# A block's routing rewritten: 32-row passes for the shift, the choice in all groups at once, and another order of updates and waits

## The diff under test

- DVE updates x[0] and x[1] before any column, and the columns are spread over the blocks in another order: three ahead of x[2], three of x[3], two of x[4], two of x[5], three of x[6], three of x[7]. Five small instructions ahead of them mark which row of a group of four is a high, a low, a root or a shift row.
- The raw products of chunks 0 to 3 all stand in block 5; the diagonal matrices are made one step later on ACT.
- Roots and shift are split into high and low parts that lie in the four rows of a 32-row group; the shift is added by 32-row fp32r products. For that ACT copies the shift twice instead of once and the roots twice instead of four times, and DVE combines each pair with one instruction.
- Diagonal products of tile 2 (chunks 0 to 3) stand before the wait for x[7], the shift of tile 2 before the choice, unread products in two waits of PE.
- The choice of the first and second expert is made in all four groups at once, beside that of the group, and masked by the group afterwards.
- DVE makes the number of rounds and the first expert's one-hot right behind PE's counts, ahead of the gates; the slots' table is made in the middle of the first gather; the gather uses two other banks; the slots' product at the end of the loop goes.

```diff
-        act.activation(shift_rows[:].rearrange("q (k p) -> q k p", k=KC), shift_read[:].rearrange("q (p k) -> q k p", k=KC),
-                       ACT.Copy).then_inc(shift_done, 1)
-    split_and_square(sa, 6, 0, KC - AHEAD, 1, 0, 2, {3: gain_diagonals, 6: shift_by_chunks})
+        act.wait_ge(rows_known, ROW_STEPS)
+        by_chunks = shift_read[:].rearrange("q (p k) -> q k p", k=KC)
+        act.activation(e_hi[:], by_chunks, ACT.Copy).then_inc(shift_done, 1)
+        act.activation(shift_rows[:].rearrange("q (k p) -> q k p", k=KC), by_chunks, ACT.Copy, scale=shift_lo_row)\
+           .then_inc(shift_done, 1)
+    split_and_square(sa, 6, 0, KC - AHEAD, 1, 0, 2, {4: gain_diagonals, 6: shift_by_chunks})
...
-    for t in range(NT):
-        act.activation(std_of[:, t], std, ACT.Copy, scale=C("pick", t * P, 1)).then_inc(std_split, 1)
+    act.activation(std_parts[:, 0], std, ACT.Copy).then_inc(std_hi_done, 1)
+    act.activation(rstd, std, ACT.Copy, scale=std_lo_row).then_inc(std_hi_done, 1)
     act.activation(scrap[:, 1:2], ones[:, 0:1], ACT.Exp)
...
-            if m == 4 and k == 3:
+            if m == 5 and k == 3:
...
-                for j in range(3):
+                for j in range(4):
...
-                of_raw(m - 1)
+                if m >= 5:
+                    of_raw(m - 1)
...
+    pe.wait_ge(x_new, KC - 1)
+    for k in range(KC // 2):
+        turn_scaled(k, 2)
     pe.wait_ge(x_new, KC)
     logits(KC - 1)
     rms_sum(1, KC - 1)
     for t in range(2):
         turn_scaled(KC - 1, t)
-    for k in range(KC // 2):
+    for k in range(KC // 2, KC - 2):
         turn_scaled(k, 2)
...
-    for k in range(KC // 2, KC):
+    for k in range(KC - 2, KC):
         turn_scaled(k, 2)
-    pe.wait_ge(shift_done, 1)
+    pe.wait_ge(row_parts, KC + 2)
...
-        pe.wait_ge(std_split, t + 1)
+        rows = slice(32 * t, 32 * (t + 1))
         for b in range(2):
-            last = pe.matmul(ps[:, turned_at(t) + b], std_of[:, t], shift_rows[:, b * T:(b + 1) * T], start=False,
+            last = pe.matmul(ps[:, turned_at(t) + b], std_parts[rows, 1], e_lo[rows, b * NT:(b + 1) * NT], start=False,
                              stop=True, skip_group_check=True)
         last.then_inc(h_turned, 1)
     add_shift(0)
     add_shift(1)
+    add_shift(2)
+    pe.wait_ge(rstd_done, 2)
+    unread(1, SSQ)
     pe.wait_ge(h_tok_done, 1)
     for k in range(KC // 2):
...
-    add_shift(2)
     for k in range(KC // 2, KC):
         turn_scaled(k, 3)
     add_shift(3)
+    unread(2, SSQ)
     def slots_of(made):
...
-        pe.wait_ge(h_tok_done, NT)
-        pe.wait_ge(onehot_done, r * 3 + 3)
-        pe.wait_ge(e_lo_done, n + 1)
+        pe.wait_ge(onehot_done, r * 3 + 1)
+        pe.wait_ge(y_evicted, n + 1)
         for b in range(2):
             for t in range(NT):
+                if b == 0:
+                    pe.wait_ge(h_tok_done, max(t + 1, 3))
                 for j in range(KC // 2):
...
+            if b == 0:
+                slots_of(r * 3 + 3)
...
-        slots_of(r * 3 + 6)
...
-    for m in range(KC):
-        c = m + AHEAD
-        if SLOTS <= c < 2 * SLOTS:
-            sa.split_lo(dve, 6, c)
-        for n in range(3 if m < 2 else 2):
-            if m < 7:
-                late_column(6 + LAM_STEPSS // 2 + n + (3 * m if m < 2 else 2 * m + 2))
-        if m == 3:
-            dve.wait_ge(bias_mm, 1)
-            dve.tensor_tensor(router_c, ps[:, 0, 0:NG + NE], PR("router_b"), ALU.add).then_inc(wr_step, 1)
...
+    def projected(m):
         sa.multiplied(dve, 6, m)
...
+    projected(0)
+    projected(1)
+    late_columns(0, 3)
+    sa.split_lo(dve, 6, 4)
+    projected(2)
+    late_columns(3, 3)
+    sa.split_lo(dve, 6, 5)
...
+    projected(3)
+    late_columns(6, 2)
+    dve.wait_ge(late_done, 3 * KC)
+    dve.scalar_tensor_tensor(out=scale2[:], in0=mod[:, 4 * KC:5 * KC], scalar=1.0, in1=PR("norm_ffn"),
+                             op0=ALU.add, op1=ALU.mult).then_inc(mod_done, 1)
+    dve.wait_ge(mod_done, KC + 1)
+    dve.tensor_tensor(w_r[:], w_r[:], scale2[:].unsqueeze(2).broadcast_to([P, KC, NG + NE]), ALU.mult)\
+       .then_inc(wr_step, 1)
+    sa.split_lo(dve, 6, 6)
+    projected(4)
+    late_columns(8, 2)
+    sa.split_lo(dve, 6, 7)
+    projected(5)
+    late_columns(10, 3)
+    projected(6)
+    late_columns(13, 3)
+    dve.wait_ge(shift_done, 2)
+    dve.wait_ge(gain_diag_done, KC)
+    dve.scalar_tensor_tensor(out=e_lo[:].rearrange("p k c -> p (k c)"),
+                             in0=e_hi[:].bitcast(F32).rearrange("p k c -> p (k c)"), scalar=with_hi[:, 1:2],
+                             in1=shift_rows[:], op0=ALU.mult, op1=ALU.add).then_inc(row_parts, 1)
+    projected(7)
     dve.sem_inc(sm.lo_done, RING)
...
     dve.tensor_scalar(iota_r[:], C("iota"), 1.0, None, ALU.add).then_inc(iota_done, 1)
+    dve.wait_ge(std_hi_done, 32 + 2)
+    dve.scalar_tensor_tensor(out=std_parts[:, 1], in0=std_parts[:, 0].bitcast(F32), scalar=with_hi[:, 0:1], in1=rstd,
+                             op0=ALU.mult, op1=ALU.add).then_inc(row_parts, 1)
...
-    first_max(lg[:, :, 0:NG], r4[:, 0], r44[:, 2], r4[:, 1], group)
-    dve.tensor_tensor(r44[:, 0], lg[:, :, 0:NG], over(r4[:, 0], 2, T4), ALU.subtract).then_inc(route_sel, 1)
...
-    link(dve.tensor_tensor(r16[:, 0].rearrange("p t (g e) -> p t g e", g=NG),
-                           lg[:, :, NG:].rearrange("p t (g e) -> p t g e", g=NG), over(group, 3, G4), ALU.mult))
-    link(dve.tensor_reduce(out=r44[:, 4], in_=r16[:, 0].rearrange("p t (g e) -> p t e g", g=NG), axis=AX.X,
-                           op=ALU.add))
-    first_max(r44[:, 4], r4[:, 4], r44[:, 2], r4[:, 5], choice1)
-    link(dve.scalar_tensor_tensor(out=r44[:, 5], in0=choice1, scalar=-BIG, in1=r44[:, 4], op0=ALU.mult, op1=ALU.add))
-    first_max(r44[:, 5], r4[:, 6], r44[:, 2], r4[:, 7], choice2)
-    dve.tensor_tensor(r4[:, 8], r4[:, 6], r4[:, 4], ALU.subtract).then_inc(route_sel, 1)
-    for n, choice in ((1, choice1), (2, choice2)):
-        link(dve.tensor_tensor(r16[:, n].rearrange("p t (g e) -> p t g e", g=NG), over(group, 3, G4),
-                               over(choice, 2, G4), ALU.mult))
...
+    dve.tensor_reduce(out=tops, in_=all_lg, axis=AX.X, op=ALU.max).then_inc(route, 1)
+    step_a = steps[0] + 1
+    steps[0] = step_a
+    step_g = step(dve.tensor_reduce(out=group_top, in_=group_lg, axis=AX.X, op=ALU.max))
+    dve.wait_ge(route, step_a)
+    step_a = step(dve.tensor_tensor(by_group(key), all_lg, over(tops, 3, G4), ALU.is_equal))
...
+    dve.wait_ge(route, step_a)
+    step_a = step(dve.scalar_tensor_tensor(out=by_group(rest), in0=by_group(choice1), scalar=-BIG, in1=all_lg, op0=ALU.mult,
+                                           op1=ALU.add))
+    dve.tensor_tensor(r44[:, 0], group_lg, over(group_top, 2, T4), ALU.subtract).then_inc(route_sel, 1)
+    dve.wait_ge(route, step_a)
+    step_a = step(dve.tensor_reduce(out=tops2, in_=by_group(rest), axis=AX.X, op=ALU.max))
+    step_g = step(dve.tensor_tensor(by_group(choice1), by_group(choice1), over(group, 3, G4), ALU.mult))
...
+    link(dve.tensor_tensor(by_four(choice2), by_four(key), each(key_max), ALU.is_equal))
+    link(dve.tensor_tensor(by_group(choice2), by_group(choice2), over(group, 3, G4), ALU.mult))
     dve.tensor_tensor(r16[:, 0], r16[:, 1], r16[:, 2], ALU.add).then_inc(route_sel, 1)
...
+    dve.wait_ge(router_mm, 2)
+    step_a = step(dve.tensor_reduce(out=rounds_f[:, 0:1], in_=ps[:, RB, NT * NE:(NT + 1) * NE], axis=AX.X, op=ALU.max))
...
+    dve.tensor_copy(rounds[:], rounds_f[:, 3:4]).then_inc(rounds_done, 1)
...
+    dve.wait_ge(iota_done, 1)
+    first_wanted()
...
-    link(dve.tensor_reduce(out=rounds_f[:, 0:1], in_=ps[:, RB, NT * NE:(NT + 1) * NE], axis=AX.X, op=ALU.max))
...
-    dve.tensor_copy(rounds[:], rounds_f[:, 3:4]).then_inc(rounds_done, 1)
-    first_wanted()
...
+        sm.split_lo(dve, base, 0)
+        dve.wait_ge(first_hi, r + 2)
+        dve.tensor_tensor(e_lo[:, 0:KC // 2].rearrange("p k c -> p (k c)"), ps[:, FIRST],
+                          e_hi[:, 0:KC // 2].bitcast(F32).rearrange("p k c -> p (k c)"), ALU.subtract).then_inc(first_lo, 1)
```

More of the change, by code:

```diff
@@ L1129, in spread, with unread @@
                 last.then_inc(done, 1)
[L1131 removed]
+            def unread(n, bank=2):
                 for _ in range(n):
[L1133 removed]
+                    pe.matmul(ps[:, bank], C("ident"), const[:, 0:T], start=True, stop=True, skip_group_check=True)
             def rms_sums(n, src=None, first=0):
@@ new lines, in by_four, with each @@
+            def by_four(values):
+                return values.rearrange("p t (g e) -> p (t g) e", g=NG)
+            def each(values):
+                return over(values.rearrange("p t g -> p (t g)"), 2, [P, NT * NG, 4])
+            group, group_top, group_key, group_max = r44[:, 3], r4[:, 0], r44[:, 2], r4[:, 1]
+            tops, tops2, key_max = r44[:, 4], r44[:, 6], r44[:, 5]
+            key, choice1, choice2 = r16[:, 0], r16[:, 1], r16[:, 2]
```

(41 more changed lines are left out.)

103 lines of the change are left out of this document (49 added, 54 removed).

## The computation

```python
sh1, sc1, g1, sh2, sc2, g2 = jnp.split(silu(c) @ ada_w + ada_b, 6, axis=-1)
x = x + g1[:, None, :] * diff_attention(modulate(rmsnorm(x, norm_mix), sh1, sc1), ...)
h = modulate(rmsnorm(x, norm_ffn), sh2, sc2)          # h * (1 + sc2) + sh2
g_logits = t @ w_rg + b_rg                            # 4 groups; t = h, 512 x 1024
g_idx = jnp.argmax(g_logits, axis=-1)
g_w = take(softmax(g_logits), g_idx)
e_logits = einsum('td,dge->tge', t, w_re) + b_re      # 4 experts in each group
e_sel = e_logits of the chosen group
top_v, top_i = lax.top_k(e_sel, 2)
gates = onehot(g_idx) * g_w * onehot(top_i) * softmax(top_v)   # 512 x 16
y = sum over the experts of (silu(t @ w_gate) * (t @ w_up) * gate) @ w_down
x = x + g2[:, None, :] * y
```

## Where the time went without the edit

| | |
|---|---|
| median of 3 runs | 1767.26 us (1767.09 to 1768.18) |
| the profiled execution | 1764.14 us, span 1762.3 us |
| PE busy | 1717.6 us, 97% of the span |
| DVE, ACT, POOL busy | 1188.6, 895.9, 247.1 us |
| granted clock of TensorE | 1.000 |

### Its profile

How to read it: one execution, slowest core, us unless ns; L and a number is a source line. 1 busy time by engine, 2 the same in 40 slices (tenths; PEclk the granted TensorE clock), 3 DMA queues, 4 the chain that set the end, 5 groups by cost and what they waited for, 6 DMA issues and landing times.

```text
span 1762.3 us, 25738 instructions
## 1 busy us (share of the span) xinstructions
PE 1717.6 (97%) x8556; PEld 1354.0 (77%) x8556; DVE 1188.6 (67%) x1816; ACT 895.9 (51%) x1322; POOL 247.1 (14%) x232
## 2 busy tenths in 40 slices
PE   6999989999999999999999999999999999999999
PEld 5777767788888877667788888887775888888887
DVE  6777775798989883555677777225797577777422
ACT  4466652688888744664444444114665344444310
POOL 0000000224343200011000000001895100000000
PEclk9999999999999999999999999999999999999999
DMA  9833213999999832112233333331662323333331
GB/s 394 311 96 96 72 62 131 368 367 387 384 386 382 333 111 76 60 61 60 84 95 95 95 97 101 118 100 52 164 156 66 96 92 99 95 95 95 120 95 60
DMA packets 79860, 273.66 MB, mean 155 GB/s; under 512 B 11244, under 2 KB 11500, under 8 KB 78512
## 3 DMA queue, kind: packets, MB, share of 16 engines
q1 hardware_dynamic: 75040, 264.61, 44.1%
q0 software_dynamic: 4464, 7.60, 1.1%
q10 hardware_dynamic: 288, 0.54, 0.1%
HBM read 256.02 MB, written 16.80 MB: 155 GB/s over the span
## 4 chain that ended last, share of the span: by engine, by line
PE 88%; DVE 4%; ACT 3%; DMA 2%; issue 1%; POOL 0%; SPq 0%; DVEq 0%; ACTq 0%; POOLq 0%
PE ps L1156 20%; PE ps L1158 20%; PE ps L1157 20%; PE ps L1424 3%; PE ps L1426 3%; PE ps L1425 3%; PE ps L1218 2%; PE ps L1446 2%; PE ps L1444 2%; PE ps L1445 2%; PE ps L1239 1%; DMA raw<-in_w_a 1%; PE ps L1805 1%; PE ps L1177 1%; PE ps L1179 1%
## 5 line engine op out<-in xcount | busy, mean ns | idle before, releaser
L1156 PE MATMUL ps<-h_hi,w_hi 128*128 128x512 f32 x1120 | 445.1, 397 | 2.1 <-DVEq L2459 1.2
L1158 PE MATMUL ps<-h_hi,w_lo 128*128 128x512 f32 x1120 | 436.7, 390 | 0.0
L1157 PE MATMUL ps<-h_lo,w_hi 128*128 128x512 f32 x1120 | 436.3, 390 | 0.0
L142 DVE TENSOR_TENSOR w_lo<-raw,w_hi 128x1024 fp32r<-128x1024 f32 x212 | 276.3, 1304 | 170.9 <-ACT w_hi L137 170.6
L137 ACT ACTIVATE w_hi<-raw 128x1024 fp32r<-128x1024 f32 x212 | 222.1, 1049 | 176.2 <-PE ps L1158 156.4
L1156 PEld LDWEIGHTS ps<-h_hi,w_hi 128*128 128x128 f32 x1120 | 210.3, 188 | 71.8 <-issue 28.6
L1158 PEld LDWEIGHTS ps<-h_hi,w_lo 128*128 128x128 f32 x1120 | 210.2, 188 | 44.9
L1157 PEld LDWEIGHTS ps<-h_lo,w_hi 128*128 128x128 f32 x1120 | 210.4, 188 | 41.5 <-issue 0.5
L182 DVE TENSOR_TENSOR w_lo<-ring,w_hi 128x1024 fp32r<-128x1024 f32 x128 | 149.7, 1221 | 25.5 <-ACT w_hi L178 25.4
L1019 ACT ACTIVATE tmp<-ps,param 128x512 f32<-128x512 f32 x88 | 68.7, 780 | 185.6 <-DVE ps L2425 185.6
L2433 DVE SCALAR_TENSOR_TENSOR tmp<-ps,param,tmp 128x511 f32<-128x511 f32 (+1 forms) x176 | 131.8, 749 | 17.6 <-DVE tmp L2433 3.1
(11 more groups left out here) (384 smaller groups left out, 2791.1 us busy)
## 6 DMA issues: line engine op xcount, KB each, us to landing
ring<-in_w_m SPq DMA_DIRECT2D x192, 512.0 KB, 6.5
raw<-in_w_b SPq DMA_DIRECT2D x180, 512.0 KB, 3.5
raw<-in_w_a SPq DMA_DIRECT2D x32, 512.0 KB, 3.9
ada_late<-in_ada_b SPq DMA_DIRECT2D x32, 512.0 KB, 4.7
ada<-in_ada_a SPq DMA_DIRECT2D x8, 1024.0 KB, 21.0
shifted<-glu SPq DMA_DIRECT2D x24, 260.0 KB, 4.9
y_dram<-o SPq DMA_DIRECT2D x8, 512.0 KB, 9.3
y_tok<-y_dram SPq DMA_DIRECT2D x8, 512.0 KB, 7.7
```

The source lines that it names most:

```text
L142: dve.tensor_tensor(self.lo[:, s, :], self.raw[:, s, :], self.hi[:, s, :].bitcast(F32), ALU.subtract).then_inc(self.lo_done, 1)
L1156: pe.matmul(dst, hi, a_hi, start=first, stop=False, skip_group_check=True)
L1157: pe.matmul(dst, hi, a_lo, start=False, stop=False, skip_group_check=True)
L1158: return pe.matmul(dst, lo, a_hi, start=False, stop=last, skip_group_check=True)
```

## On the chip

The edit hardly moved the run time (+0.17%).

Over 20 runs each, the changed kernel takes 1771.43 us (median; 1766.75 to 1776.51) and the kernel before 1767.55 (1766.28 to 1774.62). The ratio is 1.0017, 95% interval 1.0009 to 1.0025. That counts as the same, at its slow end: the interval leaves 1 out, but 0.17% is less than the 0.2% that a measurement of this kernel can tell. The forecast was 1768.9 and 1762.5 to 1771.8. The runs of the changed kernel lie in two groups, 8 between 1766.8 and 1769.0 (mean granted clock 0.996 to 0.997) and 12 between 1771.3 and 1776.5 (0.989 to 0.995), and the profiled execution (1773.18, span 1771.4, clock 0.993) is of the second while that of before (1764.14) had 1.000, so the two profiles are 9.0 us apart where the medians are 3.9.

The account below looks back on a forecast made before the run. TensorE, busy 97% of the span, was taken to bound the kernel. Terms +3.65 (stall), +2.2 (half clock) and -4.2 (routing) gave +1.65 on 1764.1, so 1765.8; the median, 3.1 above, 1768.9, range 1762.5 to 1771.8.

Parts of the forecast that it names:

- L: Start of the last logits, 307.98 us before; column blocks of the output projection lie before it, the routing after it.
- the stall: In block 7 before the last logits, PE waits 5.4 us for x[6]'s square behind the late shift read: +3.65 us.
- The half clock behind it: After PE's 5.4 us idle before x[6]'s sum, products run at 1.2 GHz: 2.2 us lost, bounds 0 and 4.4.
- After L: Routing from last logits to first expert product: 19.65 us instead of 23.8, so -4.2, bounds -2.3 and -4.7.
- the two on the path: Two of the shift's eight 32-row passes in the routing delay PE, 0.45 us together, bound 1.8.
- My case: Idle wait before x[6]'s sum, half clock and shorter routing together: +1.65 us, median 1768.9; chance 0.47.
- the other two terms: PE's wait before x[6]'s sum, +3.65 us, and the shorter routing, -4.2 us.
- rival (a): PE's wait before x[6]'s sum comes but the clock stays: -0.55 us, 1766.7; chance 0.30.
- rival (b): No wait before x[6]'s sum, the shift's read lands in time: -6.0 us, 1761.3; chance 0.10.
- (c): The weight stream binds the experts, so the routing's 4.2 us is given back: 1770.9 to 1773.1; chance 0.07.
- (d): Routing hardly shortened, about -1 us in place of -4.2: 1772.1 with the half clock; chance 0.06.
- "nothing" for the slots' pass removed at the end of the loop: At the experts' end, removing the slots' product (1.1 us) gains nothing, as it lies beside a later-ending DVE sum.
- the 3.1 between median and profiled execution of before: Added to the profiled-execution forecast of 1765.8 us to give the median of the runs, 1768.9.

Follow-up runs that it names:

- the execution without half clock: Profiled execution of the changed kernel with 5 unread products ahead of x[6]'s sum: 1763.63 us; the median of its runs is 1769.43, ratio 1.0014.
- the pauses filled: Changed kernel with the shift stored and read early and 2 unread products each at the second expert and the experts' end: 1759.00 us, ratio 0.9949.
- the early store: Changed kernel, but SP stores the shift behind adaLN column load 23 and reads it behind load 27, not behind load 31: 1763.52 us, ratio 0.9979.
- an edit of two lines: Changed kernel with columns 26 and 27 moved ahead of x[5] on DVE, SP's order unchanged: 1762.95 us, ratio 0.9970.

## Review

### Why the prediction held, and where it did not

**Before L, the stall: right.** Forecast and measured: store 294.2 and 293.89, read 298.55 and 298.17, ACT at the copies 301.85 and 301.86, PE standing 5.4 and 5.42, the sum +3.65 and +3.39.

**The half clock behind it: right in kind, too small.** The term was 2.2 (bounds 0 and 4.4); it measured 3.62, L at +7.01 for +5.85 (in two other executions, behind 4.78 and 3.54 us of idle time, 2.43 and 2.90). The pauses that kept the clock in the earlier trace rows were shorter and could not decide it. The Trainium skill, "TensorE: Matmul & The Clock Gate" (Why this matters for your kernels), which the prediction cited, has it that an idle gap brings half clock, and the rows of the stall agree: three profiled executions with it open fell (5.42, 4.78 and 3.54 idle), three with it filled did not.

**After L: right where the clock holds.** 19.65 forecast, 19.49 measured (22.81 in the two executions of this routing whose clock fell, a loss that the prediction doesn't have). The reciprocal at +2.69 (+2.75), the choice 3.10 long (3.1), the counts at +6.83 (+6.9), the cast at +8.94 (+9.0), the gather at +11.51 (+11.4), 2.57 behind the cast. The shift's six passes of 32 rows took 0.74 together, as long as the two of the fourth tile (0.73). So the six are under the 0.23 each that I took, and the two on the path, which I put at 0.45, are above it.

**The sum.** My case put the first expert product at +1.65, it came at +2.70; the half clock is 1.42 of the difference, less 0.37 that the other two terms gave back. The other mechanisms have their prices confirmed: rival (a), the stall with the clock kept, was -0.55, and the execution without half clock gave -0.5; rival (b), no stall, was -6.0, and gave -6.33 at the experts and 1759.0 with the pauses filled. (c) and (d) were wrong: what is won before the experts is kept through them, and the routing is 4.3 shorter.

**What failed is "nothing" for the slots' pass removed at the end of the loop.** It does lie beside DVE's sum, as I wrote, so the turnings start at the same time; but it also split PE's idle time into 0.58 and 0.42. Without it the 2.09 in one piece brought half clock in three of the five executions that left it open and did not have POOL and DVE collide ahead of it (1.66 us in the changed kernel), and in none of the five such executions with the pass or a fill; these are small counts. The pause of 2.67, a row of before that kept its clock, fell in five of eight when open and in none of six when filled: I read one execution as a rule.

**The median.** I carried the 3.1 between median and profiled execution of before over to the changed kernel as it stood. The new kernel's median lies 2.5 above that forecast, and that it is still inside the range, by 0.4, is in part luck: the sum was for the profiled execution, 1765.8, and that one took 1773.18, with 2.83, 1.66 and 1.6 us of half clock behind the first expert product of which the prediction has nothing. That the median rises because the new kernel has more places to lose the clock is likely, not shown: filling these places with the late store left it where it was.

Open: why the fills gain 4.5 us with the early store and nothing with the late one; what brings the stretch 60 to 70 us behind the experts' end, with PE busy ahead of it, in 8 of 14 executions; what lets the clock fall in the routing, in 3 of 9 executions with the early cast; and why the results that POOL sums are back sooner in some executions. The profiles show single executions, and the medians over runs move by more than their stretches explain.

### What to carry to other kernels

Before moving updates ahead of other work on one engine, look for the DMA queue whose next entry waits for the work that is now second: here one column held a store that left 13 us later, the engine that reads it stood for ten, and an edit of two lines turned the change from 1.0017 into 0.997. A small pass that stands in a wait may be what holds the clock, so price its removal with the idle time that it leaves in one piece. With a spread of several us between executions, take a step's price from the positions in the trace and the verdict from many runs; one profile that kept its clock proves little.

### What the hardware showed that I had not expected

- Whether a pause of 2.67 us costs the clock differs between executions of the same code around it (five of eight fell); pauses of 2.46, 2.54 and 2.89 kept it once each. All six of 3.5 us and more from 30 us on fell, three in the stall's place and three at the end of the experts. The clock also fell in sixteen places without such a pause. Most stretches priced here cost 1.5 to 3.6 us.
- An unread product of 512 columns in 32-bit takes 0.87 to 0.94 us, four times a split one's pitch of 0.23: 22 of them took 19.05, 11 took 9.61 and 2 took 1.88.
- Two splits on DVE took 6.67 in place of 2.35 when POOL's first sum had started 4.2 us ahead of them, and POOL's three sums took 10.03 when it had started 0.3 ahead.
- Near the start (19.4 to 19.7) PE's first split product has a length of 0.76 to 0.77 in all 14 profiled executions, but the granted clock reads 0.50 there in six and 1.00 in eight, before among them. In the eight, the eight products ahead of it were slow as well (2.08 in all, 1.16 to 1.36 in the six), so the pitch is the surer reading.
